# A hybrid SSD and gating block on eight cores: AdaLN products to VectorE, the x projection in three fp32r passes, and the order of the mixer's end

## The edit

1. **AdaLN.** All 80 tiles are made and summed on DVE (`modulations`, now L1276), none on POOL or ACT. POOL only issues their loads. The x loop has two buffers and `MODS_X` says where the 35 tiles of the loop stand; from then on there are five buffers. Four tiles stand with the gating of z, eight with the out projection, 21 in the first half of the MLP, seven in the second, five after it.
2. **x projection.** u and the x weights are split: high parts by ACT (`rows_high`, `x_weights_high`), low parts by DVE (`rows_low`, `x_weights_low`). 72 fp32r matmuls a tile take the place of 24 in fp32. v uses the same parts of u. The window of u for z and gate_u is put together again from its parts (`whole_window`). x weights load in halves of a unit, 512 KB.
3. **Convolution and scan.** The first tap moves to ACT (`first_tap`). The halo masks are applied to u once, in the k loop (`masked`). `segments` moves to ACT (Relu, then an exponential with scale -1). The product with scores is one instruction of 79x1264 in place of eight, the sum over directions goes, dt is multiplied into the window's turned tiles, twice 79x256. On PE both directions' states are one matmul of 256 columns (9 for 18), the window part is 8 matmuls for 4.
4. **Order of the items.** B0, C0, dt's transposes, C1, B1, then x; the sums of dt stand after the first segment of x0, the scores after the second of x1.
5. **Start.** The squares' sum over k is seven additions on DVE, then 6 matmuls for 24. Six small loads become two of one array `few`; `eye` is loaded apart.
6. **Mixer's end.** PE: z, gu, s, out (before: z, s, gu, out). DVE: gating of z, then v's norm, three tiles interleaved. gelu(gate_u) goes to `ysg`, s plus its bias to `sgb`. Activation tables are loaded ahead by a tiny activation (`load_table`).
7. **Norms.** Of the eight closing sums five stand ahead of the last group. The first two groups after a norm are interleaved over k (`both`).
8. **Conformer.** DVE makes all 31 taps of tiles 0 to 4; tiles 5 to 7 are diagonal matmuls on PE, 93. ACT's and POOL's taps go.
9. **Tail.** The last part is summed and copied in halves, the final gain is multiplied ahead of the norm, and four stores take the place of eight.

The diff, cut to its core:

```diff
-ITEMS = [("B", 0), ("B", 1), ("C", 0), ("C", 1)] + [("X", m) for m in range(KT)]
+ITEMS = [("B", 0), ("C", 0), ("C", 1), ("B", 1)] + [("X", m) for m in range(KT)]
...
+MODS_X = [(0, 0, 1, 1, 0, 1)] + [(1, 1, 1, 0, 1, 1)] * 6 + [(0, 0, 1, 0, 0, 1)]
...
-CONV_GROUPS = ((0, 1), (2, 3), (4, 5), (6,))
...
+CONV_GROUPS = ((0, 1), (2, 3), (4,))
+DIAG_TILES, DIAG_BANKS = (5, 6, 7), (7, 4, 5)
...
+                n = t - N_ADA0
+                if n == ADA_SMALL + 2:
+                    pool.wait_ge(group_done, GROUP["v", 3, 2])
+                if ADA_PREV[n] is not None:
+                    pool.wait_ge(S["ada_used"], ADA_PREV[n] + 1)
+                dst, full, _n = ada_tile_of(t)
+                pool.dma_start(dst, ada[n]).then_inc(full, 16)
...
+                for n, s in enumerate(segments_of("X", m)):
+                    b = begin(("X", m, s))
+                    if m == 0:
+                        pe.wait_ge(S["u_parted"], n + 1)
+                    for k in range(KT):
+                        high, low = high_rows(s, k, k + 1), u_low[:, k, s * SEG:(s + 1) * SEG]
+                        pe.matmul(PS[:, b, 0:SEG], w_high[:, k, :], high.rearrange("p a n -> p (a n)"), start=k == 0, stop=False)
+                        pe.matmul(PS[:, b, 0:SEG], w_high[:, k, :], low, start=False, stop=False)
+                        ins = pe.matmul(PS[:, b, 0:SEG], w_low[:, k, :], high.rearrange("p a n -> p (a n)"), start=False, stop=k == KT - 1)
+                    ins.then_inc(group_done, 1)
+                    between(n)
...
-                for d in range(2):
-                    for c in range(NT):
-                        ins = pe.matmul(PS[:, 6, d * P:(d + 1) * P], btok[:, c, g * P:(g + 1) * P], xw[:, d, c * P:(c + 1) * P],
-                                        start=c == 0, stop=c == NT - 1)
+                for c in range(NT):
+                    ins = pe.matmul(PS[:, 6, 0:2 * P].rearrange("p (d e) -> p d e", d=2), btok[:, c, g * P:(g + 1) * P], xw[:, :, c * P:(c + 1) * P],
+                                    start=c == 0, stop=c == NT - 1)
...
+                if kind != "C":
+                    act.activation(cv[n][:, 0:NT * P].rearrange("p (c w) -> p c w", w=P), xp[n][:, T0:COLS].rearrange("p (c w) -> p c w", w=TW)[:, :, 0:P],
+                                   ACT.Identity, scale=w, bias=bias)
+                act.activation(cv[n][:, NT * P:NT * P + WIN], xp[n][:, 0:WIN], ACT.Identity, scale=w, bias=bias).then_inc(S["tap_ready"], 1)
...
+                for hl in range(2):
+                    for d in range(2):
+                        for b in range(2):
+                            j = d * 16 + 2 * m + hl
+                            ins = act.activation(scanw[q][0:JB, hl, d, b, :], abc[0:JB, q, d, hl, :], ACT.Relu, scale=-1.0, bias=acsj[0:JB, b, j:j + 1])
...
+            def rows_high(s):
+
+                for k0, k1 in ROW_RUNS[s]:
+                    act.activation(high_rows(s, k0, k1), u[:, k0:k1, s * SEG:(s + 1) * SEG], ACT.Copy).then_inc(S["u_high"], 1)
...
+                act.activation(x_high[SLOT[no]], x_raw[SLOT[no]], ACT.Copy).then_inc(S["x_high"], 1)
...
-                dve.scalar_tensor_tensor(out=junk[:, :], in0=w, scalar=1.0, in1=csil[:, :], op0=ALU.mult, op1=ALU.mult,
+                dve.scalar_tensor_tensor(out=w, in0=w, scalar=1.0, in1=csil[:, :], op0=ALU.mult, op1=ALU.mult,
                                          accum_out=mod[:, t:t + 1]).then_inc(S["ada_used"], 1)
...
+            def modulations(n):
+
+                for t in [t for _i, t in zip(range(n), todo)]:
                     ada_tile(t)
...
+            def scan_product(m):
+
+                g, w = m // (KT // GROUPS), scanw[m % 2][0:JB].rearrange("p h d b i -> p h d (b i)")
...
+                    ins = dve.tensor_tensor(u_low[:, k0:k1, cols], u[:, k0:k1, cols], high_rows(s, k0, k1).bitcast(F32), ALU.subtract)
+                ins.then_inc(S["u_parted"], 1)
...
+                dve.tensor_tensor(x_low[i], x_raw[i], x_high[i].bitcast(F32), ALU.subtract).then_inc(S["x_parted"], 1)
...
+                modulations(next(some))
+                convolve(4 + m, lambda: modulations(next(some)))
...
+                modulations(next(some))
+                scan_product(m)
+                modulations(next(some))
                 if m >= 2:
                     outputs(m - 2)
+                modulations(next(some))
...
+            for m in range(KT):
+                gated(m)
+                modulations(m % 2)
             dve.wait_ge(S["v_rstd"], 1)
             dve.wait_ge(S["sg_loaded"], 16 * 3)
             for c in range(3):
                 steps.mark(dve.tensor_scalar(v[c], v[c], mv[:, c, 0:1], vr[:, c:c + 1], ALU.subtract, ALU.mult))
...
+            for c in range(3):
+                steps.settle(but=2)
+                steps.mark(dve.tensor_tensor(v[c], v[c], by_rows(sgln[:, 0, :]), ALU.mult))
+            for c in range(3):
+                steps.settle(but=2 - c)
+                dve.tensor_tensor(v[c], v[c], by_rows(sgln[:, 1, :]), ALU.add).then_inc(S["v_ready"], 1)
...
+            mixed(0)
+            for g in range(1, KT):
                 mixed(g)
-            dve.wait_ge(read_by["dve"], READ["s", KT - 1][1])
-            for m in range(KT):
-                read_act(("gu", m))
-                dve.tensor_tensor(ysg[:, m, :], ysg[:, m, :], zt[:, m % 2, :], ALU.mult).then_inc(S["sg_ready"], 1)
```

901 lines of the change are left out of this document (492 added, 409 removed).

## What the kernel has to compute

```python
u = modulate(h, norm_mix_g, sh1, sc1)        # rmsnorm(x, g) * (1 + scale) + shift
proj = u @ w_in                              # z, xbc, dt, (gate_u, v)
xbc = silu(dwconv_centred(xbc, conv_w, conv_b))          # width 5
y = ssd_bidirectional(xs, dt, a, bm, cm) + d_skip * xs   # both directions
y = y * silu(z);  y_ssd = rmsnorm(y by groups)
gate_u, v = split(gelu(uv));  v = layernorm(v)
s = einsum('gqk,bnkgc->bnqgc', sg_w, v) + sg_b;  y_sg = gate_u * s
h = h + g1 * (concat(y_ssd, y_sg) @ w_out)
h = h + g2 * (relu(u2 @ w1) ** 2 @ w2)
# layer 2: Conformer
a = pw1(u);  a = a[:C] * sigmoid(a[C:])
a = dwconv(a, width 31);  a = silu(layernorm(a));  h = h + g1 * (a @ w_pw2 + b)
h = h + g2 * mlp(h);  out = rmsnorm(h)
```

## Where the time went without the edit

| | |
|---|---|
| median of 3 runs | 865.02 us (861.88 to 866.46) |
| the profiled execution, own time: its span | 865.0 us |
| cores' spans | 848.2 to 865.0 us, core 0 the slowest |
| mean granted clock of TensorE | 0.921 on core 0, 0.930 on both dies |
| PE busy | 743.1 us (86%) |
| DVE busy | 518.9 us (60%) |
| ACT, POOL busy | 350.5, 223.3 us |
| HBM read | 169.93 MB, 197 GB/s over the span |

### Its profile

How to read it: one execution, slowest core, us unless ns; L and a number is a source line. 1 busy time by engine, 2 the same in 40 slices (tenths; PEclk the granted TensorE clock), 3 DMA queues, 4 the chain that set the end, 5 groups by cost and what they waited for, 6 DMA issues and landing times.

```text
span 865.0 us, 12412 instructions; the slowest of 8 cores (848.2 to 865.0 us)
## 1 busy us (share of the span) xinstructions
PE 743.1 (86%) x4171; PEld 598.1 (69%) x4171; DVE 518.9 (60%) x849; ACT 350.5 (41%) x609; POOL 223.3 (26%) x189
## 2 busy tenths in 40 slices
PE   5689989969998986959589989999999935889996
PEld 2244555446555554959589989999998935878885
DVE  0132985989999999953262323441001997468884
ACT  3436225444454347371133021114002733567763
POOL 0000116555645564631120000100000663013100
PEclk9879969979999999879868999999999978899999
DMA  8997062534434535424943998996656620499980
GB/s 246 240 325 228 0 129 97 173 113 145 161 114 137 169 114 161 147 98 120 299 152 121 296 386 268 326 340 260 248 239 243 245 97 2 150 310 324 342 332 25
DMA packets 34574, 171.29 MB, mean 198 GB/s; under 512 B 4016, under 2 KB 8400, under 8 KB 20304
## 3 DMA queue, kind: packets, MB, share of 16 engines
q1 hardware_dynamic: 21472, 125.66, 43.7%
q0 software_dynamic: 11520, 41.95, 14.7%
q10 hardware_dynamic: 1520, 2.89, 1.4%
HBM read 169.93 MB, written 0.54 MB: 197 GB/s over the span
## 4 chain that ended last, share of the span: by engine, by line
PE 51%; issue 18%; DVE 15%; DMA 8%; ACT 4%; SPq 2%; POOL 0%; DVEq 0%; ACTq 0%; POOLq 0%
PE PS L704 8%; PE PS L715 8%; PE PS L734 5%; PE PS L747 5%; PE PS L683 4%; PE PS L777 3%; DMA ring<-units 3%; DMA xw<-sgw 3%; PE PS L511 2%; PE PS L528 2%; PE PS L649 2%; DMA abc<-acsD 2%; PE PS L804 2%; DVE wtt L1503 2%; DVE arena L1273 2%
## 5 line engine op out<-in xcount | busy, mean ns | idle before, releaser
L427 POOL TENSOR_TENSOR prod<-adar,csil 128x1024 f32<-128x1024 f32 x49 | 128.1, 2614 | 128.7 <-ACT prod L824 94.8
L528 PE MATMUL PS<-big,ring 128*128 128x450 f32 (+1 forms) x416 | 154.5, 531 | 2.7 <-ACT arena L881 2.7
L528 PEld LDWEIGHTS PS<-big,ring 128*128 128x128 f32 x416 | 78.0, 193 | 74.5 <-issue 74.5
L1276 DVE SCALAR_TENSOR_TENSOR arena<-arena,par_s 128x1152 f32<-128x1152 f32 (+1 forms) x88 | 117.1, 1393 | 0.8
L419 POOL DMA_DIRECT2D adar<-ada x80 | 45.5, 569 | 270.3 <-DVE junk L1134 167.9
L1436 DVE SCALAR_TENSOR_TENSOR sm<-PS,mod,sm 128x158 f32<-128x158 f32 (+1 forms) x32 | 11.0, 363 | 95.6 <-PE PS L715 65.0
L824 ACT ACTIVATE prod<-prod 128x1024 f32<-128x1024 f32 x49 | 51.5, 1051 | 38.3 <-POOL prod L427 38.1
L447 POOL TENSOR_TENSOR arena<-arena,prod 128x256 f32<-128x256 f32 (+1 forms) x48 | 36.1, 752 | 113.4 <-ACT prod L1093 107.4
L1530 DVE TENSOR_TENSOR w_lo<-ring,w_hi 128x2048 fp32r<-128x2048 f32 x20 | 45.8, 2292 | 12.0 <-ACT w_hi L1045 12.0
L715 PE MATMUL PS<-big,ring 128*128 128x158 f32 x384 | 52.2, 297 | 0.0
L715 PEld LDWEIGHTS PS<-big,ring 128*128 128x128 f32 x384 | 51.9, 189 | 0.0
(11 more groups left out here) (232 smaller groups left out, 1358.4 us busy)
## 6 DMA issues: line engine op xcount, KB each, us to landing
ring<-units SPq DMA_DIRECT2D x81, 1024.0 KB, 8.2
adar<-ada POOLq DMA_DIRECT2D x80, 512.0 KB, 4.0
big<-units SPq DMA_DIRECT2D x28, 1024.0 KB, 8.6
big<-xT SPq DMA_DIRECT2D x8, 675.0 KB, 13.6
abc<-acsD SPq DMA_DIRECT2D x8, 316.0 KB, 4.7
prod<-wb SPq DMA_DIRECT2D x1, 1024.0 KB, 27.0
btok<-sgln ACTq DMA_DIRECT2D x1, 1024.0 KB, 11.9
sm<-xT ACTq DMA_DIRECT2D x1, 632.0 KB, 8.8
```

The source lines that it names most:

```text
L427: pool.tensor_tensor(prod[:, b, :], src, csil[:, :], ALU.mult).then_inc(S["prod_ready"], 1)
L528: ins = pe.matmul(PS[:, b, 0:c1 - c0], w[:, k, i % 2 * P:(i % 2 + 1) * P], u[:, k, c0:c1], start=k == 0, stop=k == KT - 1)
L1276: ins = dve.scalar_tensor_tensor(out=dst, in0=src, scalar=w, in1=dst, op0=ALU.mult, op1=ALU.add)
```

## Expected

The prediction took PE to bound the MLP and parts, DMA the start, and DVE the stretches between where PE has holes. Stage terms summed to -109, with dropped tenths -110, from 865.0 to 755 us; range 735 to 790.

## Timing with the edit

Change in run time: -12.3%.

The changed kernel took 757.04 us (median of 6 runs, 755.66 to 762.18); the kernel before took 864.51 beside it (6 runs, 860.75 to 866.46). The ratio is 0.8772, with a 95% interval from 0.8745 to 0.8799: 12% faster. The forecast was 755.0. The profiled execution has a span of 755.3 us on its slowest core, and the eight cores' spans lie between 741.3 and 755.3, at mean granted clocks of 0.970 to 0.981.

A forecast was written before the change was run, and what follows sets the result against it.

The forecast's parts named there:

- Start, -6: First 82.5 us: fewer bytes ahead of the second X unit and squares' sum moved to DVE save 6 us, bounds -2 and -9.
- To the turn, -16: From 82.5 to 161.9 us: DVE's chain, with no products on POOL, shortens the stage from 79.4 to 63 us.
- Loop, -34: Loop over x tiles, 161.9 to 331.2 us: PE becomes the bound at about 22.7 us a period; 169.3 becomes 135 us.
- v stage, -24: From 331.2 to 411.1 us: waits go and PE's own work of 56 us remains, for 80 before.
- z, gu and s, -15: From 411.1 to 476.2 us: z and gu back to back close the hole for `zt`; 50 us, with s at 10.2.
- Out -1, MLP +4: From 476.2 to 655.9 us: early sums of squares save 1; AdaLN loads beside weights cost 4, bounds 0 and +11.
- Convolution, -11: From 655.9 to 729.5 us: five tiles on DVE, three diagonal ones on PE; 73.6 becomes 62.3 us.
- To the parts, -4: From 729.5 to 759.6 us: two table loads leave the path and sums are split, saving 4 us, bounds -1 and -5.
- DVE stays the bound: Rival, 785 us, chance 0.12: in the x loop eight taps stay at 12.9 us, the period with stalls 27.
- DMA binds: Rival, 768 us, chance 0.14: MLP pays 11 for 4, z and gu 5 for 2, w1's first units 3 late; +13.
- Faster than summed: Rival, 740 us, chance 0.09: fp32r matmul at 0.190 gives 8.6 us, a shorter start 3, DMA wholly covered 4.
- slower: Rival, 1076 us, chance 0.03: in x's projection an fp32r matmul costs as much as an fp32 one, 0.76 us; +321.

## Afterwards

### Why the prediction was right, and which of its steps were not

**Start, -6: mis-sized.** It gave 10.6 and lies beyond the bound of 9. I counted the bytes ahead of the second X unit and multiplied by the mean bandwidth of the stage. PE's last wait for a load in this stage is for an AdaLN unit, long before; before, and now:

```profile
47.15 1.94 PE L474 MATMUL PS<-ring,cst 128*32 128x256 f32 x16 [3.48 <-DMA ring<-units]
```

```profile
37.00 1.93 PE L513 MATMUL PS<-ring,cst 128*32 128x256 f32 x16 [2.29 <-DMA ring<-units]
```

It ends 10.15 us earlier, and behind it PE works nearly without a hole in both kernels, for 35.35 us before and 34.90 now. Up to that point the queues brought 11.8 MB at 251 GB/s before and 10.8 MB at 292 now. At the old rate the bytes are worth 4.1 us, near the 3.7 of the sum; the other 6.0 are the rate, which I had put down as "a little more" for the fine packets. In the stage 873 packets were under 512 bytes before and 560 are now. No run takes the small loads and the order of the issues apart.

**To the turn, -16: held**, 61.1 for 63. The chain of DVE is nearly to the letter: eight taps 6.58, first low part 3.91 for the 4.0 taken from the earlier trace rows, softplus steps of 352 elements in 0.53 with no long one among them (2.49 in the earlier trace rows).

**Loop, -34: size right, one step wrong.** PE's period was to be 22.3 to 22.7 and is 21.8, just under the 22 to 23.5 that I named as a sign; the fp32r matmul was to be 0.205 by scaling by columns and is 0.204. Wrong is that PE alone bounds it with 2.5 us of slack on DVE. DVE's own work is 19.6 of a period (206.50 to 229.06 less the wait), as summed (20.2), but it waits 2.5 to 3.0 for a load, not 0.5, which was one of the signs named for being wrong: the landing time of the earlier trace rows is a median over all the tiles of the kernel before, and at the tightest place it is 6.3. So PE's period of 21.8 and DVE's of 19.6 plus 2.5 to 3.0 are tied, and without the third pass only 1.4 a tile is gained. The sign that I named, no wait for `xw` above 1 us, also failed on the first turn in the loop (5.14 at 154) and on the last (1.08). The 27.0 that I read as the period before is DVE's busy time over six; the turns were 28.1 to 29.8 apart. The forecast was added up from below and does not rest on it, but the worth of the loop's parts does.

**v stage, -24: 5.4 too much.** It was to be 56, which is PE's own work at the full clock. PE does 57 of work in 61.4 us, at a granted clock of 0.94: a wait of 1.08 us for `xw` and one of 3.32 for `st`, whose copy stood on ScalarE behind a load, and matmuls at 1.2 GHz after it (the first eight of the v parts take 2.11 us, the later ones 1.12). I had costed the waits of this stage at nothing, and not named what covers the v units' loads. With the copy moved out of the way another wait of 3.53 us came in its place, so which chain holds this stage stays open. Of my reasons for the gain, the earlier parts of u were not needed: AdaLN's move alone gives 22, more than the 18.5 of the whole change.

**z, gu and s, -15: 6.3 too little.** The order was right and the size off in one term: s at 10.2 us. I took it from the earlier trace rows as the price of its matmuls, and it was their price at the half clock. Before, a wait of 10.43 us stood ahead of z's last part and one of 2.65 right ahead of s. The run with s ahead of gu reproduces the price, 10.2 behind a wait of 12, for 5.3 without. Of the remaining 1.4, 0.8 is the DMA term, of whose 2 us 1.2 showed.

**Out -1, MLP +4: held** (39.6 and 145.0 for 144). The MLP's term had been weighed between PE's cover (0) and the bytes (+11). Of its 5.3, 3.55 is the wait at h2 that comes from late loads, by way of DVE's squares: the mechanism, but by another route than a wait for `ring`. Behind it the first 128 records of h2 take 19.1 us, where the same number later takes 17.4.

**Convolution, -11: 3.6 too much.** By the sum PE ended last, at 58 to 59 us, and DVE at 51 (10 and 40.8); it is DVE that ends last, at 64. DVE's first tap starts 15.9 us into the stage, not 10: five AdaLN tiles (6 us) stand between the norm's gains and the first gate, and two gate values wait for ScalarE's `zt` after that, 3.17 us for the first. 155 taps with the gate values take 48.2 us (571.8 to 620.0) where 155 x 0.263 = 40.8 were counted; the values of zt and y, and first taps of 0.35, were left out of the sum. PE's side was right by luck: its projections end 40.0 us into the stage and not 34.5, and its three diagonals take 20.9 and not 24.5. PE's last diagonal and DVE's last tap were to end within 3 us of each other, and lie 3.1 apart (616.8 and 619.9). Three diagonal tiles are better than two, with which the kernel is some 9 slower.

**To the parts, -4: -0.6 came.** The waits shrank as summed: 4.93 to 2.82 and 3.15 to 1.87, 3.4 together. But PE's own work grew from 20.3 to 22.5 us. The matmuls of the sum at 623.68 take 3.75 us, where before they took 2.02, and the stage's first 14 us are at a granted clock of 0.66, against 0.76. The price of the work at the lower clock was the term left out. Ahead of it PE now waits 2.75 us for DVE's last sums, where before it waited 0.47; whether that wait is what lowers the clock, no run tells. Parts +0.9, within 0 to +2; tail -2.3 for -2.

So of some -110 the errors are -4.6, -1.9, -1.8, +5.4, -6.3, +0.6, +1.0, +3.6, +3.4, +0.9 and -0.3, which cancel to nothing. The main mechanism was right, and that the total came within 2 us is luck.

**The rivals.** *DVE stays the bound* is refuted for the taps (6.66, and 6.58 in the kernel before with AdaLN on DVE), and its mechanism is real only with products on POOL, as the run with them shows (26.6 a period, where the rival said 27). *DMA binds* is half true: the stretch from z to h2 runs at 0.97 to 1.00, waits for AdaLN loads come to 50 us on DVE (38.4 and 11.8), and most of every gain ahead of z is given back to it; half of the loads' bytes are worth 6 to 10 us by the run without them, where the rival put the cost at 13. *Faster than summed* and *slower* had their price refuted by the fp32r matmul's 0.204. *No gain* is refuted everywhere.

**The parts one by one.** AdaLN off POOL gives 46 alone; undone one at a time in the changed kernel, the order of the mixer's end gives 22, fp32r for fp32 19, the third diagonal tile 9, the norms 3.6. That is some 100 of 107, but these were taken from two different kernels and are not shares of one sum: the 22 of the order hold a hole of 12 us ahead of s and the half clock behind it, where the run with AdaLN alone has its hole elsewhere and s at full pace. The start's 10.6, the rest of the convolution and scan, and the tail were not taken apart by any run. Once POOL is silent PE's projection becomes the bound (the run with AdaLN alone: 143.3 of 144.8 us busy), and there a shorter projection shows. That x in fp32r would be worth little in the kernel before, where DVE bound, I conclude from the earlier trace rows; it was not tried.

### What to carry to other kernels

Before moving work between engines, look for pairs of rows of the same instruction at two prices (the earlier trace rows here, 12.87 and 6.58 us): the cheap one is what it costs alone, and what runs beside the dear one is what to remove. Take the price of matmuls from a place where PE was busy ahead of them, and a load's landing time from a place as crowded as the one it will stand in. And when several edits each gain ahead of a stretch in which the DMA share is 1.0, expect the stretch to take them back; cut its bytes, or the slots' holding time, instead.

### What the runs showed of the hardware

The same s matmuls take 5.3 us at a granted clock of 1.00 and 10.2 at 0.50 after PE has stood idle for 12 us; the idle stretch itself shows 0.65. So this hole costs its length and about 5 us more of the work behind it. Behind the 3.55 us at the start of h2, 128 records take 19.1 us for 17.4.

POOL's products of 128x512 slow DVE instructions with two SBUF inputs, though the engines share no data: two products (2.23 us) after each load made four tap instructions 5.67 us for 3.33, and one 0.32 us addition 1.62. POOL's side shows it too: the same two products took 3.96 us where DVE's long taps ran beside them.

A load of 512 KB issued by POOL landed after 4.0 us (median) in the kernel before, 4.7 in the loop of the changed kernel, 6.2 over all of it, and 15.3 for the 18 loads into `prod`, most of them in the stretch with the queues at 0.99. The core reached 338 GB/s at a share of 1.00 over 43.7 us, as the earlier trace rows had suggested with 321 at 0.95. The Trainium skill (DMA: Bandwidth & Descriptors, Specifications) states some 358 GB/s of HBM for a core; the stages with a share of 0.99 to 1.00 stay at 334 to 338.
